# Small products between the weight slots of the gate-up stages

**Profile.** How to read it: one execution, slowest core, us unless ns; L and a number is a source line. 1 busy time by engine, 2 the same in 40 slices (tenths; PEclk the granted TensorE clock), 3 DMA queues, 4 the chain that set the end, 5 groups by cost and what they waited for, 6 DMA issues and landing times.

```text
span 1984.9 us, 40944 instructions
## 1 busy us (share of the span) xinstructions
PE 1886.6 (95%) x15728; PEld 1848.8 (93%) x15728; DVE 1213.2 (61%) x1480; ACT 993.7 (50%) x1301; POOL 722.7 (36%) x607
## 2 busy tenths in 40 slices
PE   6999999999999999999999998997999889979997
PEld 6999999999999999999999988987999789969997
DVE  5545586666556646676665566556774755657754
ACT  4434565454344444555543456455654464556542
POOL 4661211257417621302376002503661105215631
PEclk9999999999999999999999989998999889999999
DMA  6546544456455555444564532222554423215543
GB/s 227 190 150 214 176 148 147 169 183 203 163 197 204 190 177 201 143 151 150 191 203 166 187 138 93 86 86 87 199 182 161 141 101 107 86 55 179 191 152 124
DMA packets 48938, 312.33 MB, mean 157 GB/s; under 512 B 5680, under 2 KB 6832, under 8 KB 19888
## 3 DMA queue, kind: packets, MB, share of 16 engines
q1 hardware_dynamic: 48096, 307.84, 45.2%
q10 hardware_dynamic: 720, 2.84, 0.4%
HBM read 309.61 MB, written 1.05 MB: 157 GB/s over the span
## 4 chain that ended last, share of the span: by engine, by line
PE 70%; DVE 9%; ACT 8%; DMA 7%; issue 3%; POOL 2%; ACTq 0%; DVEq 0%; SPq 0%; POOLq 0%
PE ps L545 18%; PE ps L546 17%; PE ps L547 17%; DMA raw<-in_down_dram 5%; ACT w_hi L1201 5%; DVE w_lo L1682 4%; PE ps L902 3%; PE ps L550 3%; PE ps L551 3%; PE ps L552 3%; PE ps L713 1%; PE ps L753 1%; DMA raw<-in_in_dram 1%; DVE conv L2009 1%; DVE rstd L1688 1%
## 5 line engine op out<-in xcount | busy, mean ns | idle before, releaser
L1682 DVE TENSOR_TENSOR w_lo<-raw,w_hi 128x2048 fp32r<-128x2048 f32 (+1 forms) x320 | 692.4, 2164 | 360.6 <-ACT w_hi L1201 359.9
L545 PE MATMUL ps<-xn,w_hi 128*128 128x256 f32 x2688 | 763.9, 284 | 39.4 <-DVE xn L1695 26.4
L546 PE MATMUL ps<-xn,w_hi 128*128 128x256 f32 x2688 | 755.1, 281 | 0.0
L547 PE MATMUL ps<-xn,w_lo 128*128 128x256 f32 x2688 | 754.8, 281 | 0.0
L1201 ACT ACTIVATE w_hi<-raw 128x2048 fp32r<-128x2048 f32 (+1 forms) x320 | 558.9, 1748 | 151.7 <-DMA raw<-in_down_dram 89.7
L545 PEld LDWEIGHTS ps<-xn,w_hi 128*128 128x128 f32 x2688 | 517.0, 192 | 47.5 <-DVE xn L1695 22.1
L546 PEld LDWEIGHTS ps<-xn,w_hi 128*128 128x128 f32 x2688 | 515.6, 192 | 0.7 <-issue 0.5
L547 PEld LDWEIGHTS ps<-xn,w_lo 128*128 128x128 f32 x2688 | 515.2, 192 | 0.0
L545 PE MATMUL ps<-h,w_hi 128*128 128x256 f32 x1056 | 294.4, 279 | 2.5 <-DVE w_lo L1682 2.4
L547 PE MATMUL ps<-h,w_lo 128*128 128x256 f32 x1056 | 293.7, 278 | 0.0
L546 PE MATMUL ps<-h,w_hi 128*128 128x256 f32 x1056 | 293.7, 278 | 0.0
(11 more groups left out here) (328 smaller groups left out, 2684.7 us busy)
## 6 DMA issues: line engine op xcount, KB each, us to landing
raw<-in_gu_dram SPq DMA_DIRECT2D x132, 1024.0 KB, 4.9
raw<-in_in_dram SPq DMA_DIRECT2D x68, 1024.0 KB, 4.9
raw<-in_down_dram SPq DMA_DIRECT2D x96, 704.0 KB, 4.1
raw<-in_out_dram SPq DMA_DIRECT2D x16, 1024.0 KB, 4.9
raw<-in_pb_dram SPq DMA_DIRECT2D x4, 1024.0 KB, 4.7
raw<-in_pa_dram SPq DMA_DIRECT2D x4, 1024.0 KB, 4.8
tables_all<-in_tables_dram ACTq DMA_DIRECT2D x1, 1648.0 KB, 6.8
rows<-in_rows_dram SPq DMA_DIRECT2D x2, 768.0 KB, 5.4
```

Of the source, the lines that this page charges most:

```text
L545: pe.matmul(out, w, xh, start=first, stop=False)
L546: pe.matmul(out, w, xl, start=False, stop=False)
L547: return pe.matmul(out, wl, xh, start=False, stop=last)
L1682: dve.tensor_tensor(w_lo[:, r, 0:elems], raw[:, k % RAW_RING, 0:elems], w_hi[:, r, 0:elems], ALU.subtract).then_inc(lo.sem, 1)
```

**Timings so far.**

| what | before |
|---|---|
| time, median of 2 (lowest, highest) | 1983.24 us (1979.24, 1987.24) |
| the profiled execution's own time | 1986.72 us |
| its span | 1984.9 us |
| its mean granted TensorE clock | 0.973 |
| TensorE products, busy | 1886.6 us (95%), 15728 records |
| VectorE, ScalarE, GpSimd busy | 1213.2, 993.7, 722.7 us |
| DMA | 312.33 MB, mean 157 GB/s |

**Reference program.**

```python
D_MODEL = 1024; SEQ = 256; DEPTH = 2; D_FF = 2816

def _swiglu(h, w_gu, w_down):
    gate, up = jnp.split(h @ w_gu, 2, axis=-1)
    return (jax.nn.silu(gate) * up) @ w_down
...
    for l in range(DEPTH):
        x = x + 0.5 * _swiglu(_rms_norm(x, ffn1_norm[l]), ffn1_w_gu[l], ffn1_w_down[l])
        x = x + _hybrid_mixer(_rms_norm(x, mix_norm[l]), w_in[l], ...)
        x = x + 0.5 * _swiglu(_rms_norm(x, ffn2_norm[l]), ffn2_w_gu[l], ffn2_w_down[l])
...
def _conv_glu_ffn(h, ffn_up, ffn_conv, ffn_conv_bias, ffn_down):
    u = _causal_dwconv(h @ ffn_up, ffn_conv) + ffn_conv_bias
    gate, val = jnp.split(u, 2, axis=-1)
    return (jax.nn.gelu(gate, approximate=True) * val) @ ffn_down
```

**Modification.** In the loop of each gate-up stage, ahead of a slot's 48 products and behind the wait for its weights, a small group of products goes into bank 7, from which nothing reads it. In the first block each of the four slots of a round has a kind of its own (0 to 3), with a wait for the tables beside it; in the second the first slot has kind 0, and the third has kind 4 in layer 0 and kind 5 in layer 1. `w_hi` and `xn` are fp32r, `ones_d`, `ident` and `rstd` are f32; P is 128, T is 256.

```diff
@@ -581,12 +581,31 @@
             s = xn_lo_even if c % 2 == 0 else xn_lo_odd
             pe.wait_ge(s.sem, s.upto(at, k * KC // 2 + c // 2 + 1))
 
+        def aside(kind, r):
+            bank = AUX + 1
+            if kind == 0:
+                pe.matmul(ps[:, bank, 0:P], w_hi[:, r, 0:P], xn[:, 0, 0, 0:P], start=True, stop=True)
+            elif kind == 1:
+                pe.matmul(ps[:, bank, 0:1], ones_d[:], ident[:, 0:1], start=True, stop=True)
+            elif kind == 2:
+                pe.matmul(ps[:, bank, 0:72], xn[:, 0, 0, 0:P], w_hi[:, r, 0:72], start=True, stop=True)
+            elif kind == 3:
+                pe.matmul(ps[:, bank, 0:T], w_hi[:, r, 0:P], xn[:, 0, 0], start=True, stop=True)
+            elif kind == 4:
+                pe.matmul(ps[:, bank, 0:64], ones_d[:], ident[:, 0:64], start=True, stop=True)
+            elif kind == 5:
+                for i in range(2):
+                    pe.matmul(ps[:, bank, i * P:(i + 1) * P], rstd[:, i * P:(i + 1) * P], ident[:], start=True, stop=True)
+
         def gate_up(at, st, k, prev):
 
             wide(at, st, 0, 0, xn, KC, k - 1, lambda: mean_square(at, k), prev)
             wide(at, st, 1, 0, xn, KC, None, None, prev)
             with pe.Fori(0, (FC - 2) // 4) as g:
                 for j in range(2, 6):
+                    slot(at, st, j, g)
+                    pe.wait_ge(ready.sem, 16 * N_TABLES)
+                    aside(j - 2, (st.slot0 + j) % RING)
                     wide(at, st, j, g, xn, KC)
 
         def slot(at, st, j, g=0):
@@ -1141,6 +1160,11 @@
             wide(at, st2["gu"], 1, 0, xn, KC)
             with pe.Fori(0, (FC - 2) // 4) as g:
                 for j in range(2, 6):
+                    slot(at, st2["gu"], j, g)
+                    if j == 2:
+                        aside(0, (st2["gu"].slot0 + j) % RING)
+                    if j == 4:
+                        aside(4 + layer, (st2["gu"].slot0 + j) % RING)
                     wide(at, st2["gu"], j, g, xn, KC)
             down(at, st2["down"], 0, st2["gu"])
             mean_square_direct(at, 2, AUX, DOWN_ADDED, down_sum)
```

**Outcome.** Run time went up by 0.92%.

The changed kernel takes 2004.73 us (2001.35 to 2008.12) against 1983.24 us, 1.0092 times the time before, with a 95% interval of 1.0047 to 1.0136: 21.5 us slower, and within 2%.

The account below looks back on a forecast made before the run. The prediction took the gate-up stages to be bound by TensorE. Added products of 5.5 us (kinds 0 and 2), 2.4 (3), 7 (1), 2 (4) and 3.8 (5) made 20.7 us on 1983.24, giving 2004 us, range 1992 to 2020.

Parts of the forecast that it names:

- TensorE bounds the stage, and the waits cost nothing: Gate-up stage: TensorE busy for all of 122.00 us with 1029 products, no gap between them; nothing waits for the new results.
- Kinds 0 and 2 by weight loads and not by columns, at 0.11 us, and kind 3 at 0.119 us: Gate-up loops: 50 groups of kinds 0 and 2 cost 5.5 us; 20 whole products of kind 3 cost 2.4 us.
- 0.35, 0.4 and 0.75 us for the f32 kinds: Gate-up loops, price per group: kind 1 at 0.35 us (7 us), kind 4 at 0.4 (2 us), kind 5 at 0.75 (3.8 us).
- What is put into the stream lengthens the stage by its own price alone: Gate-up stages: TensorE's stream has no gap, so added products lengthen the stage by their own price, 20.7 us in sum.
- The other side, all groups at 0.66 us and 2049 us: Gate-up loops: waits and type changes stop loading weights ahead; 100 groups cost 66 us; slower by over 2%, chance 0.10.

**Why the prediction was right.**

Forecast were 2004 us, within 1992 to 2020, and slower by about 1%; measured were 2004.73 us, 1.0092 times the time before (1.0047 to 1.0136). The direction and the size were right, the sum was not: two errors of about 5 us, the f32 kinds priced too high and a change of the stream's pace left out, cancelled. That the forecast was met within 1 us is luck: each of the two times is the median of two runs, and 19 other runs of the kernel before lie between 1973.83 and 1994.98 us.

**Main cause.** The 105 added products lie in a stream of TensorE that is full, so each lengthens it. With the added waits alone and no product the kernel took 1.0018 times the time before (0.9990 to 1.0047). The six gate-up loops grew by 21.2 us in the trace. Of that 16.4 us are the products' own price and 5.1 us come from 24 more slots at the slower cadence, at 0.213 us each (48 products 117.8 instead of 113.3 ns apart); shorter stalls at the loops' first slots gave 0.3 us back (2.2 us in place of 2.5). The price is read from the loops without a stall, as what they took over the 108.8 us of a loop without products in the fast cadence, less 0.213 us for each slow slot: 2.94 us in a loop of the first block (taken four times), 1.74 in the fifth stage and 2.88 in the sixth.

**TensorE bounds the stage, and the waits cost nothing: right.** The small products have no idle time ahead of them, and with the waits alone there was no gap at 117 of 120 slot edges. The other three, at first slots of a loop, had stalls of 1.1 to 1.5 us; the kernel before has two such stalls.

**Kinds 0 and 2 by weight loads and not by columns, at 0.11 us, and kind 3 at 0.119 us: right in size.** Kind 0 cost 0.34 us from the product ahead to the second one behind, less two intervals, 0.11 us; kind 2 0.12; kind 3 0.113. Products of 16 to 224 columns in the same place cost 0.11 to 0.12 us as well. So columns did not set the price; that the weight load did was not shown. The Trainium skill, "TensorE: Matmul & The Clock Gate", section "Back-to-back issue gap", says that in a stream of pairs of a weight load and a product the spacing is set by both; the trace agrees in that 128 columns came no cheaper than 256.

**"0.35, 0.4 and 0.75 us for the f32 kinds": too high, the term that was mis-sized.** These were taken between two rows: one f32 product of 256 columns (0.66 us) and two of one column at the end of a stage (0.51 us). In the same way of counting, kind 1 (one column) cost 0.227 us, kind 4 (64 columns) 0.227 and kind 5 (two of 128) 0.454. So 12.8 us forecast for them were 20 times 0.227, 5 times 0.227 and 5 times 0.454, 7.9 us. An f32 product is two records, and in all six kinds a record cost about one interval of the stream: 140 records at 0.114 us are 16.0 us, against 16.4 us read from the loops and 20.7 us forecast. The 0.33 us a record of the f32 product of 256 columns did not carry over to products of up to 128.

**What is put into the stream lengthens the stage by its own price alone: the step that failed.** The prediction took one interval, 0.119 us, for the pace of the stream. It had read it in the first stage, the only one of six whose loop ran at the slow cadence in that trace; the other five ran at 113.3 ns. Kind 0 with its 128 columns throws the fast cadence into the slow one until the next group that turns it back: one slot of four in the first block (18 of 80), two of four in the fifth stage (10 of 20). In the sixth stage 16 of 20 slots were slow, and kind 0 was not alone in that: kind 5 kept the slow cadence three times and threw the fast one into it twice, and kind 0 turned the slow one back only two times of four. 20 of 120 slots were slow before, all in one stage that met the slow cadence without any added product; 44 were slow after. That it is kind 0's width was shown for the first five stages by widening it to 256 columns: they then had no slow loop slot. The sixth met the slow cadence ahead of its loop in that run and kept it, and the six loops took 675.7 us in place of 680.7, with more to compute. With one half product at every loop slot the loops took 682.6 us, with one whole product 673.2.

**The other side, all groups at 0.66 us and 2049 us, did not come:** the dearest group, two f32 products, cost 0.45 us, and the others 0.11 to 0.23 us.

**What to carry to other kernels.**

In a full stream of TensorE a small product costs about a whole interval (here 0.11 us, and two of them for an f32 product of up to 128 columns) however few its columns, and it may change the pace of the whole products behind it for as long as nothing else breaks the stream; here a product of 256 columns cost less in all than one of 128. Take the pace from every stage, by the number of products in a full window or by starts, before one interval is put into a sum. When whole kernels scatter by 1%, count the intervals in the trace: they repeat to the nanosecond where the times only overlap.

**What the runs showed of the hardware that was not expected.**

- A stream of fp32r products of 256 columns, each with its own weight load, runs 113.3 or 117.8 ns apart at the same granted clock of 1.00, and keeps either for a whole stage of about 1000 products. In the records of the slow one nearly every weight load starts 114 to 115 ns ahead of its product, and the product is shown for 281 ns; in the fast one 110 and 276 ns.
- From the fast cadence, fp32r products of 16 to 160 columns turned it slow, those of 192, 224 and 256 did not. A product of 72 columns with the operands' roles swapped did not either, so width alone is not the rule. Some groups had the same cadence behind them whichever they met: the f32 product of one column and that of 64 always the fast one, two f32 products of 128 columns always the slow one (8 times from slow, 2 from fast), and two half products in a row the fast one where no stall lay beside them. One half product mostly turned either into the other.
- A stall of about 1 us at the start of a loop had sometimes the one and sometimes the other behind it. A stage's loop that is slow throughout costs 4.3 us (20 times 0.213). It may be part of why the kernel before scatters between 1974 and 1995 us; that was not shown, nor was what inside TensorE makes the two cadences.
